# Experts taken in pairs, with the routing product in four column groups and one more weight transfer held

### Which function is being tuned?

```python
def expert_choice_ffn(h, w_router, w_gate, w_up, w_down):
    b, s, _ = h.shape
    cap = max(1, EC_FACTOR * s // N_EXPERTS)            # 64
    logits = jnp.einsum('bsd,de->bse', h, w_router).astype(jnp.float32)
    aff = jax.nn.softmax(logits, axis=-1)
    g, idx = lax.top_k(jnp.swapaxes(aff, 1, 2), cap)
    xe = h[bidx, idx]
    a = jnp.einsum('becd,edf->becf', xe, w_gate)        # 1024 -> 2048
    u = jnp.einsum('becd,edf->becf', xe, w_up)
    ye = jnp.einsum('becf,efd->becd', jax.nn.silu(a) * u, w_down)
    ye = ye * g[..., None].astype(ye.dtype)
    return jnp.zeros_like(h).at[bidx, idx].add(ye)

# hybrid_layer:  x = x + merged @ w_out
#                h2 = rmsnorm(x, ffn_norm_g)
#                return x + expert_choice_ffn(h2, ...)
# second_block:  return rmsnorm(x, final_norm_g)
```

### Which lines change?

- Order: TensorE takes gate and up of both experts of a pair, then both down products. The transposes of the first expert stand between the two gate and up products, those of the second between the two down products; each expert of a pair has its own transposed activation (`act_e`) and output bank. The chunks are fetched in the same order: sixteen of gate and up, then eight of down.
- One more transfer is held: chunk 2 goes to a place of its own, used once, so that ten chunks are fetched ahead of the first given-back slot.
- Routing: the router weights become the stationary operand, padded to 32 columns. Feature tile k goes to column group k mod 4 of one bank; the four partial sums are copied and then added and turned by four products with `pick`. The transposes of the second half of `x` are spread over the output product. GpSimd's product with the norm gain waits for the affinities, and ScalarE does the softmax's Exp ahead of scaling `h2`.
- End: the last pair's results rotate over four banks, and the final norm of a token tile stands between the sums of the following ones.
- One eviction moved: in the first three units of the differential attention the feature eviction (`wa_feature`) stands ahead of the Exp on ScalarE.

The diff, cut to its core:

```diff
...
+        h2g, junk4 = fing, ohst
+        affT = ar(25600, S)[0:NE]
+        wk = ar(26112, S)[0:NE]
...
+        once_slot, ONCE = ar(9216, 2 * SLOT), 2
...
+        def chunk_place(n):
+
+            return once_slot if n == ONCE else eslot[slot_use(n) % ES]
+
+        def chunk_landed(n):
+
+            return (once_landed, 32) if n == ONCE else (elanded[slot_use(n) % ES], 16 * (slot_use(n) // ES + 1))
...
+        def slot_user_before(n):
+
+            r = slot_use(n) - ES
+            return r if r < ONCE else r + 1
...
 
-        ECH = 12
-        NEC = ECH * NE
+        ECH = 24
...
+        def act_bank(e, i):
+
+            return i if e % 2 else 5 - i
+
+        def out_bank(q, i):
+
+            return i % 4 if q == PAIRS - 1 else 6 + i % 2
...
+                dst = chunk_place(n)
+                if c < 16:
+                    e, w, k = 2 * q + c // 8, (wg_e, wu_e)[c % 2], c % 8 // 2
                     src = w[e, 2 * k * P:2 * (k + 1) * P, :].rearrange("(p j) n -> p (j n)", j=2)
...
+                    e, i = 2 * q + (c - 16) // 4, c % 4
+                    src = wd_e[e, i * 4 * P:(i + 1) * 4 * P, :].rearrange("(p j) n -> p (j n)", j=4)
...
             sp.wait_ge(g_ps, 2 * NB * KT)
             expert_chunk(0)
             expert_chunk(1)
             sp.wait_ge(m_done, NB * KT)
-            expert_chunk(2)
-            expert_chunk(3)
+            for n in range(2, 5):
+                expert_chunk(n)
             sp.wait_ge(w_split, NH)
-            expert_chunk(4)
             expert_chunk(5)
+            expert_chunk(6)
             sp.wait_ge(wo2_ps, 8)
-            expert_chunk(6)
             expert_chunk(7)
+            expert_chunk(8)
             sp.wait_ge(rt_ps, 1)
-            expert_chunk(8)
-            for n in range(ES, NEC):
-                sp.wait_ge(e_chunks, given_back(n - ES))
+            expert_chunk(9)
+            for n in range(ES + 1, NEC):
+                sp.wait_ge(e_chunks, given_back(slot_user_before(n)))
                 expert_chunk(n)
...
-            pool.wait_ge(x3_done, 8)
+            pool.wait_ge(m_done, NB * KT)
...
-            pool.wait_ge(in_moe, 32)
+            pool.wait_ge(in_moe, 16)
+            pool.wait_ge(affd, 1)
...
+                if u < 3:
+                    for j in fill_ended(FILL1, u, 0):
+                        wa_feature(j)
...
-                for j in fill_ended(FILL1, u, 0):
-                    wa_feature(j)
+                if u >= 3:
+                    for j in fill_ended(FILL1, u, 0):
+                        wa_feature(j)
...
+            for kb in (4, 6):
+                act.wait_ge(n_tp, 32 + kb + 1)
+                A(hT[:, kb, :], ps[:, kb - 4, :], F.Copy).then_inc(n_evA, 1)
             act.wait_ge(half_done, 1)
             A(ssq[:], ssq[:], F.Sqrt, bias=epsb[:], scale=1.0 / D).then_inc(n_rt, 1)
-            for kb in (4, 6):
-                act.wait_ge(n_tp, 32 + kb + 1)
-                A(hT[:, kb, :], ps[:, kb, :], F.Copy).then_inc(n_evA, 1)
-            act.wait_ge(n_xn, nbase[4] + 1)
+            act.wait_ge(rt_ps, 1)
+            A(parts_T, ps[:, 4, :], F.Copy).then_inc(parts_ev, 1)
+            A(mx[:, 0, 0:1], epsb[:], F.Exp)
+            act.wait_ge(lg_done, 1)
+            A(lg, lg, F.Exp).then_inc(lexp, 1)
             for t in range(TT):
                 A(h2[:, t, :], x[:, t, :], F.Copy, scale=rstd[:, t:t + 1]).then_inc(xs_done, 1)
-            act.wait_ge(lg_done, 1)
-            A(lg, lg, F.Exp).then_inc(lexp, 1)
-            for e in range(NE):
-                q, a = e // 2, e % 2
-                act.wait_ge(e_chunks, 24 * e + 16)
-                for i in range(2):
...
+            for q in range(PAIRS):
+                for a in range(2):
+                    e = 2 * q + a
+                    act.wait_ge(e_chunks, 48 * q + 16 * (a + 1))
+                    for i in range(2):
...
+                act.wait_ge(og_ps, q + 1)
+                if q:
+                    act.wait_ge(c_ps, 8 * q)
+                A(ohst, ps[:, 7, :], F.Copy).then_inc(st_done, 1)
+                for a in range(2):
+                    act.wait_ge(e_chunks, 48 * q + 32 + 8 * (a + 1))
                     if q:
...
-            dve.wait_ge(n_tp, 32 + 6)
-            V.tensor_copy(hT[:, 5, :], ps[:, 5, :]).then_inc(n_evD, 1)
+            for kb in (5, 7):
+                dve.wait_ge(n_tp, 32 + kb + 1)
+                V.tensor_copy(hT[:, kb, :], ps[:, kb - 4, :]).then_inc(n_evD, 1)
             dve.wait_ge(n_sq, nbase[4] + 2 * TT)
             V.tensor_tensor(ssq[:], half_ssq[:, 0, :], half_ssq[:, 1, :], ALU.add).then_inc(half_done, 1)
-            dve.wait_ge(n_tp, 32 + 8)
-            V.tensor_copy(hT[:, 7, :], ps[:, 7, :]).then_inc(n_evD, 1)
             dve.wait_ge(n_rt, nbase[4] + 1)
             V.reciprocal(rstd[:], ssq[:]).then_inc(n_xn, 1)
             dve.wait_ge(n_xn, nbase[4] + 1)
-            dve.wait_ge(rt_ps, 1)
-            link(V.tensor_tensor(lg, ps[:, 0:TT, 0:NE], rstd[:].unsqueeze(2).to_broadcast([P, TT, NE]), ALU.mult))
+            dve.wait_ge(lg_ps, 1)
+            link(V.tensor_tensor(lg, ps[:, 5, 0:TT * NE].rearrange("p (t e) -> p t e", t=TT), rstd[:].unsqueeze(2).to_broadcast([P, TT, NE]), ALU.mult))
...
+            def transposed(e):
+
+                for i in range(2):
+                    dve.wait_ge(tr_ps, 2 * e + i + 1)
...
+            for q in range(PAIRS):
+                if q:
                     combined(q - 1, 0)
                     combined(q - 1, 1)
-                gated_up(e, 0)
-                if a == 0 and q:
+                gated_up(2 * q, 0)
+                if q:
                     combined(q - 1, 2)
...
-                if a == 0 and q:
+                gated_up(2 * q, 1)
+                if q:
                     for i in range(4, 8):
                         combined(q - 1, i)
-                if a and not last:
+                transposed(2 * q)
+                gated_up(2 * q + 1, 0)
+                gated_up(2 * q + 1, 1)
+                if q + 1 < PAIRS:
                     tokens_out(q + 1)
...
+                transposed(2 * q + 1)
+                if q + 2 < PAIRS:
                     one_hot(q + 2)
-                dve.wait_ge(e_chunks, 24 * e + 24)
-                if a == 0 and q:
-                    dve.wait_ge(c_ps, 8 * q)
-                V.tensor_copy(Y[64 * a:64 * a + 64, 512:1024], ps[64:128, 4, :]).then_inc(yD_done, 1)
...
+
+            dve.wait_ge(in_moe, 32)
+            for t in range(TT):
+                combined(PAIRS - 1, 2 * t)
+                combined(PAIRS - 1, 2 * t + 1)
+                if t:
+                    normed(t - 1)
+            normed(TT - 1)
...
             to_tokens([ps[:, t, :] for t in range(TT)], tile_of, (mg_hi, mg_lo), KT, wo2_ps, None, merged_half)
-            to_tokens([ps[:, 4 + t, :] for t in range(TT)], tile_of, (mg_hi, mg_lo), KT, wo2_ps, None, first_half_T)
+            def second_half_T(t):
+
+                pe.wait_ge(n_evA, 32 + 2)
+                pe.wait_ge(n_evD, 32 + 2)
+                pe.wait_ge(x3_done, TT + t + 1)
+                for kb in range(4, KT):
+                    last = nc.tensor.transpose(ps[:, kb - 4, t * P:(t + 1) * P], x[:, t, kb * P:(kb + 1) * P], ident[:])
+                    if t == TT - 1:
+                        last.then_inc(n_tp, 1)
+
+            to_tokens([ps[:, 4 + t, :] for t in range(TT)], tile_of, (mg_hi, mg_lo), KT, wo2_ps, None, first_half_T,
+                      lambda t: second_half_T(t - 2) if t >= 2 else None)
             assert at[0] == NH
-
-            def route(k):
-
+            second_half_T(2)
+            second_half_T(3)
+            pe.wait_ge(in_small, 96)
+            for k in range(KT):
                 pe.wait_ge(n_evD if k % 2 else n_evA, 32 + k // 2 + 1)
-                for t in range(TT):
-                    last = mm(ps[:, t, 0:NE], hT[:, k, t * P:(t + 1) * P], wr[:, k, :], start=(k == 0), stop=(k == KT - 1))
-                return last
-
-            pe.wait_ge(n_evA, 32 + 2)
-            pe.wait_ge(n_evD, 32 + 2)
-            pe.wait_ge(in_small, 96)
-            for k in range(4):
-                route(k)
-            pe.wait_ge(x3_done, 2 * TT)
-            for kb in range(4, 8):
-                x_T(kb)
-            for k in range(4, 8):
-                last = route(k)
+                g = 32 * (k % 4)
+                last = mm(ps[g:g + 32, 4, :], wr[:, k, :], hT[:, k, :], start=(k < 4), stop=(k >= 4))
             last.then_inc(rt_ps, 1)
+            pe.wait_ge(parts_ev, 1)
+            for t in range(TT):
+                last = mm(ps[:, 5, t * NE:(t + 1) * NE], parts_T[:, t * P:(t + 1) * P], pick, start=True, stop=True)
+            last.then_inc(lg_ps, 1)
...
+                banks = 4 if q == PAIRS - 1 else 2
                 for i in range(8):
                     t, half = i // 2, i % 2
-                    if i >= 2:
-                        pe.wait_ge(cb_done, 8 * q + i - 1)
```

(147 more changed lines are left out.)

50 lines of the change are left out of this document (12 added, 38 removed).

### What does the profiler show before the change?

One profiled execution on the slowest core, in us unless ns is written; L12 is line 12 of the kernel. 1 busy time (PEld: TensorE's weight loads), 2 busy tenths in 40 slices (PEclk: granted clock), 3 DMA queues, 4 the chain that ended last, 5 costly groups with the idle time before them and its releaser, 6 DMA issues.

```text
span 2550.8 us, 27144 instructions
## 1 busy us (share of the span) xinstructions
PE 2353.2 (92%) x11369; PEld 1541.0 (60%) x11369; DVE 857.9 (34%) x1272; ACT 535.5 (21%) x1135; POOL 964.5 (38%) x462
## 2 busy tenths in 40 slices
PE   7999999999999999998999998899889888898987
PEld 5777787888887876765678886443324334343432
DVE  3764844555302027644414463111111111111012
ACT  3253542211102025666311102000000000000001
POOL 6545665888876762111178885000000000000000
PEclk9999999999999999999999998899999999999998
DMA  5212223322222321111023336699999999999995
GB/s 168 83 50 67 68 99 116 99 91 93 98 99 85 99 83 34 50 67 34 17 83 99 99 125 272 253 428 428 428 428 427 427 428 428 428 428 428 429 427 247
DMA packets 129027, 531.60 MB, mean 208 GB/s; under 512 B 6962, under 2 KB 89099, under 8 KB 103691
## 3 DMA queue, kind: packets, MB, share of 16 engines
q1 hardware_dynamic: 127467, 524.50, 51.8%
q10 hardware_dynamic: 1440, 5.37, 0.6%
HBM read 525.66 MB, written 4.19 MB: 208 GB/s over the span
## 4 chain that ended last, share of the span: by engine, by line
PE 74%; DMA 15%; DVE 6%; ACT 2%; issue 1%; POOL 1%; ACTq 0%; POOLq 0%; DVEq 0%
DMA arena<-in_w_exp_up 11%; PE ps L1420 7%; PE ps L1422 7%; PE ps L1421 7%; PE ps L2129 7%; PE ps L2102 7%; DMA ring<-in_w_exp_up 5%; PE ps L1740 5%; PE ps L2060 2%; PE ps L1512 2%; PE ps L1438 2%; PE ps L1436 2%; PE ps L1437 2%; PE ps L1514 1%; PE ps L1513 1%
## 5 line engine op out<-in xcount | busy, mean ns | idle before, releaser
L518 POOL TENSOR_TENSOR w_lo<-ring,w_hi 128x1024 fp32r<-128x1024 f32 x222 | 548.0, 2469 | 227.9 <-ACT w_hi L625 212.5
L515 POOL TENSOR_TENSOR w_hi<-ring,one 128x1024 fp32r<-128x1024 f32 x196 | 383.6, 1957 | 384.2 <-PE ps L1422 97.1
L2102 PE MATMUL ps<-ring,arena 128*64 128x512 f32 x944 | 346.9, 608 | 35.5 <-DMA arena<-in_w_exp_up 20.7
L2102 PE MATMUL ps<-arena 128*64 128x512 f32 x944 | 350.7, 615 | 27.7 <-DMA arena<-in_w_exp_up 11.9
L582 POOL TENSOR_TENSOR arena<-arena 128x512 f32<-128x512 f32 x8 | 8.4, 1049 | 800.6 <-PE ps L2072 781.6
L1420 PE MATMUL ps<-h_hi,w_hi 128*128 128x512 f32 x624 | 243.1, 390 | 0.0
L1422 PE MATMUL ps<-h_hi,w_lo 128*128 128x512 f32 x624 | 242.9, 389 | 0.0
L1421 PE MATMUL ps<-h_lo,w_hi 128*128 128x512 f32 x624 | 242.8, 389 | 0.0
L2102 PEld LDWEIGHTS ps<-ring,arena 128*64 128x64 f32 x944 | 109.1, 140 | 189.9 <-issue 188.0
L2102 PEld LDWEIGHTS ps<-arena 128*64 128x64 f32 x944 | 110.8, 141 | 150.5 <-issue 150.5
L930 ACT ACTIVATE arena<-ps 64x1024 f32<-64x1024 f32 x32 | 30.8, 1009 | 550.3 <-PE ps L2102 550.3
(11 more groups left out here) (339 smaller groups left out, 4227.9 us busy)
## 6 DMA issues: line engine op xcount, KB each, us to landing
ring<-in_w_exp_gate SPq DMA_DIRECT2D x33, 2048.0 KB, 33.9
arena<-in_w_exp_up SPq DMA_DIRECT2D x33, 2048.0 KB, 30.2
arena<-in_w_exp_gate SPq DMA_DIRECT2D x26, 2048.0 KB, 34.9
ring<-in_w_exp_up SPq DMA_DIRECT2D x26, 2048.0 KB, 30.4
ring<-in_w_exp_down SPq DMA_DIRECT2D x26, 2048.0 KB, 30.4
arena<-in_w_exp_down SPq DMA_DIRECT2D x26, 2048.0 KB, 31.9
ring<-in_w_in SPq DMA_DIRECT2D x34, 1024.0 KB, 5.1
ring<-in_ffn_w_up SPq DMA_DIRECT2D x22, 1024.0 KB, 5.1
```

Source lines behind the costliest of these rows:

```text
L515: nc.gpsimd.tensor_tensor(hi, w, one[:].unsqueeze(2).to_broadcast(list(w.shape)), ALU.mult).then_inc(w_high, 1)
L518: nc.gpsimd.tensor_tensor(lo, w, hi.bitcast(f32), ALU.subtract).then_inc(w_split, 1)
L2102: last = mm(ps[64 * i:64 * i + 64, c, :], xeT[:, k, a * CAP:(a + 1) * CAP], w[:, c * 512:c * 512 + 512], start=(k == 0), stop=(k == KT - 1))
```

### How fast was the old version?

| | |
|---|---|
| time, median of 3 runs | 2552.47 us (2548.88 to 2555.78) |
| profiled execution: own time, span | 2552.58 us, 2550.8 us |
| busy: TensorE, weight loads | 2353.2 us (92%), 1541.0 us (60%) |
| busy: VectorE, ScalarE, GpSimd | 857.9 us (34%), 535.5 us (21%), 964.5 us (38%) |
| DMA | 531.6 MB, mean 208 GB/s |
| expert chunks, 2 MB each: issue to landing | 30 to 36 us (medians of the kinds) |
| mean granted TensorE clock | 0.975 |

### What did the forecast say?

The prediction took the expert stage as bound by its weight stream. The stream ending some 14.5 us earlier, about 9 us from pair order and 2 from banks and norm made 25.5 us less: 2527 us, range 2518 to 2538.

### Faster or slower?

Change in run time: -0.83%.

The changed kernel takes 2532.54 us (median of 4, 2531.24 to 2533.89) against 2553.98 us for the kernel before, measured beside it: 21.4 us less, ratio 0.9917 with a 95% interval of 0.9905 to 0.9929. A second series gave 2533.58 against 2554.31 us, 20.7 us less, ratio 0.9914 (0.9901 to 0.9928). The prediction was 2527 us, so the time is inside the range, 5.5 us above the point.

A forecast was written before the change was run, and what follows sets the result against it.

The forecast's parts named there:

- The stream bounds the middle: Expert stage from 1620 us until near the end: bound by the weight stream at 428 GB/s, TensorE staying ahead.
- the rival: Expert pairs: longer chain makes TensorE the bound, stream stalls about 5 us per pair, 40 us back, 2567 us; slower: chance 0.03.
- The routing saves 9.5 us: Routing ahead of the stream: fewer, wider products about 7 us less; softmax without GpSimd's gain product beside it 2.5 us less.
- One more transfer held saves 4.9 us: Start of the weight stream: one more held transfer takes 2.1 MB out of it, at 428 GB/s 4.9 us.
- The order changes only the end: Expert stage: pair order credited only behind the last landing, about 9 us; no cost counted at the stream's start.
- The end saves 9 us by the order and 2 us by banks and norm: After the last bytes: only half a chunk of down product follows, about 9 us; four banks and interleaved norm, about 2.

### Why was the prediction right in direction, and where its sum failed?

The main cause of the 21 us is that less stands ahead of the stream of expert weights and behind it, while the stream itself still runs at 428 GB/s. Ahead of it the routing is shorter: with the old routing put back the kernel took 2541.6 us instead of 2533, 8 to 9 us. Behind it the last down product no longer waits for a last gate and up product: with the old order put back the kernel took 2539.5 us, some 6 us. The moved eviction adds about 3 us (2536.7 us with it back, beside 2533.6), which is not certain beyond the scatter.

- *The stream bounds the middle.* Right. Share 1.01 at 428 GB/s before and after, with TensorE busy 92.7 of 100 us in the new order. So the rival, that the longer chain of a pair would make TensorE the bound and stall the stream (2567 us), fell.
- *The routing saves 9.5 us.* Right in mechanism and nearly in size. The products and transposes fell from 13.5 to 5.6 us and the softmax from 4.5 to 1.8 (1569.35 to 1571.16 us), 10.6 us together. With the old routing back, the way from the output product to the first given-back chunk grew by 8.2 us and the median by 8 to 9. In the traces 6 to 7 us of it reached the end: from the end of the output product to the end of the span it was 971.7 us, against 964.6 to 965.8 in three executions with the new routing, so part of the way may be absorbed. The softmax part is GpSimd's: an operation of 128 x 64 elements with two SBUF inputs took 1.63 us while GpSimd's gain product ran, and 0.24 us once that product waited for the affinities. Its neighbours with one SBUF input took 0.23 us in both. The Trainium skill (SBUF — State Buffer, section SBUF: two separate sides) states that a VectorE operation with two SBUF inputs and a GpSimd operation that reads SBUF lock each other out of a shared port for a whole instruction. The trace agrees: in the changed kernel GpSimd's product starts at 1571.60 us, after these operations, and the max and replace operations that it then overlaps keep their 0.69 and 0.75 us.
- *One more transfer held saves 4.9 us.* Wrong: it saves nothing in this order. Without it the kernel took 2532.8 us, beside 2533.6 with it. The step failed because it took the first given-back transfer for the point from which the stream runs unbroken. The point is the transfer behind chunk 8 (the ninth fetched), which waits until TensorE has used the second expert's first gate chunk. That is 42.0 us after the first given-back transfer; ten chunks ahead leave seven transfers to fill the time (34.3 us at 4.9 us each), and nine leave eight (39.2 us) for the 40.5 us that it was there, so the stream runs dry either way. In six executions in the new order the end came 883.6 to 884.6 us after that transfer, whatever lay before it.
- *The order changes only the end.* Wrong, and left out of the sum. In the old order chunk 8 belongs to the first expert's down product and comes back 37.1 us after the first given-back transfer; in the pair order it is 42.0. TensorE begins with it after 32.0 us in both, but as a down chunk it is used up in 5.1 us, and as a gate chunk, done together with its up chunk, in 10.0. So the stream from its first given-back transfer to its last bytes takes 904.2 to 906.9 us in the pair order with ten ahead and 902.9 in the old one: 1 to 4 us of the gain are given back.
- *The end saves 9 us by the order and 2 us by banks and norm.* The first is nearly right: from the last bytes to the end of the span it was 28.0 us with the old order put back and 19.6 in the changed kernel, 8.4 us. The 2 us of down product behind the last bytes became 3.1, since TensorE was still at the last but one chunk when they came. The second was too large. From the end of the down product to the end of the span it was 17.9 us before, 17.4 with the old order and the new end, and 16.5 in the changed kernel: 0.4 to 1.3 us.
- *The eviction* had no term. The stretch of its Exp instructions took 115.1 to 117.8 us in six executions with the move and 119.4 us in the two without it, 1.6 to 4.3 us less, and the median gained about 3 us; no trace shows that gain at the end.

The sum by medians: routing 8 to 9, order about 6 (8.4 at the end less 1 to 4 at the start), eviction about 3, banks and norm about 1, held transfer 0; together 18 to 19 of the 21 us measured. Some 2 us, about the scatter of these medians, stay unassigned. So a sum of 25.5 was too large by the held transfer and by what the order costs at the start, and partly made up by the eviction. That the point lay within 5.5 us of the result is in part luck: a term of 4.9 us that was not there and two left out, one of either sign.

What stays open: moving the first transposes behind the second expert's products, so that chunk 8 comes back sooner, took 2532.4 us, 1.2 us less, inside the scatter. In its trace chunk 8's transfer left 39.1 us after the first, against 39.9 to 42.0 in the other runs in this order with ten ahead; whether the start of the stream can be sped up by this is not settled. What the held transfer is worth in the old order is open too: chunk 8 comes back after 37.1 us there, between the 34.3 us of seven transfers and the 39.2 of eight, so by estimate 2.1 of its 4.9 us would be left.

### What carries over to other kernels?

A deeper prefetch pays only if the slots come back in time: list when each slot is given back, set a line with the transfer's own time through them, and the latest slot above the line is where the stream really starts. Here that was the ninth chunk, 42.0 us after the first give-back with 34.3 us of transfers to fill the time. In a stage bound by its stream, look for gains in what stands ahead of the first transfer that must wait and behind the last byte, and put last the work that needs the fewest steps after its data. Before reading a shift of a few microseconds out of two traces, see how far two executions of one kernel lie apart, and measure from an event that both share.

### What was not expected of the hardware?

- Two executions of the same kernel differed by 4.3 us at the first given-back transfer (1603.63 and 1607.93 us), and by 0.5 us from there to the end.
- The stream thins out before its last bytes: in the kernel before, the mean share of the DMA engines falls to 0.60, 0.53 and 0.41 in the 2 us windows from 2516 to 2522 us, so the last bytes come some 3 us later than bytes at full rate would. Which engines stand idle is not shown.
- In the changed kernel TensorE waited for Silu and its product (1629.25 to 1632.84 us). Within this pause its granted clock fell to 0.50 of full, 1.2 GHz, and it stayed there until about 1641.5 us, through eight transposes and the first products behind them. The second expert's gate and up product took 30.57 us, against 27.47 at the full clock for the first one of the next pair. With the old routing put back the clock stood at 0.50 for some 3 us around the same work.
